# Weights laid out unit by unit in DRAM, one contiguous run per partition

## The diff under test

The host writes every large weight in the order in which the stage buffer holds it. Before, a partition's part of a unit came from DRAM as separate rows of the weight matrix: eight rows of 2 KB for `w_mod`, `w_in`, gate and up, rows of 4 KB for down, rows of 1 KB for three parts of `w_in`. After, it is one run of up to 16 KB; an expert's half is one run of 8 KB. The two units that were put together from three matrices with three loads each are one array with one load. The bytes, the buffers, the order of loads and all waits of the computing engines are the same; `landed` counts one load for each unit.

```diff
         def unit_source(l, name):
-            w = ins["w_in"][l]
-            if name == "q":
-                return [(0, 8 * QR, w[:, 0:QR], 8)]
...
-            if name[0] == "p":
-                c = slice(512 * int(name[1]), 512 * int(name[1]) + 512)
-                return [(0, 2048, ins["w_pa"][l][:, c], 4), (2048, 3072, ins["w_pb"][l][:, c], 2),
-                        (3072, 4096, ins["w_pc"][l][:, c], 2)]
...
+            return ins["unit_" + name][l]
...
                 def mod_source(g):
-                    return ins["w_mod"][l].rearrange("(k p) (g n) -> g p k n", p=P, n=512)[g]
+                    return ins["w_mod"][l, g]
...
-                    sp.dma_start(stage[:, n % RING, :].rearrange("p (k n) -> p k n", k=8),
-                                 mod_source(SEQS[l][p][1])).then_inc(s_stage[n % RING], 16)
+                    sp.dma_start(stage[:, n % RING, :], mod_source(SEQS[l][p][1])).then_inc(s_stage[n % RING], 16)
...
-                    parts = unit_source(l, name)
-                    for j, (a, b, src, k) in enumerate(parts):
-                        ins_ = sp.dma_start(stage[:, n % RING, a:b].rearrange("p (k n) -> p k n", k=k),
-                                            src.rearrange("(k p) n -> p k n", p=P))
-
-                        ins_.then_inc(s_stage[n % RING], 16)
-                gate, up, down = (ins[w][l].rearrange("e (k p) n -> e p k n", p=P)
-                                  for w in ("moe_w_gate", "moe_w_up", "moe_w_down"))
+                    sp.dma_start(stage[:, n % RING, 0:unit_width(l, name)], unit_source(l, name)).then_inc(s_stage[n % RING], 16)
+                gate, up, down = (ins[w][l] for w in ("moe_w_gate", "moe_w_up", "moe_w_down"))
...
-                        sp.dma_start(stage[:, i, half_at(half)].rearrange("p (k n) -> p k n", k=k // 2),
-                                     src[:, half * (k // 2):half * (k // 2) + k // 2]).then_inc((s_stage, s_second)[half][i], 16)
+                        sp.dma_start(stage[:, i, half_at(half)], src[:, half_at(half)]).then_inc((s_stage, s_second)[half][i], 16)
...
+    def by_partition(w):
+
+        return w.reshape(*w.shape[:-2], -1, P, w.shape[-1]).swapaxes(-3, -2)
+
+    def flat(w):
+        return c(w.reshape(*w.shape[:-2], -1))
...
+        "w_mod": c(by_partition(a["w_mod"]).reshape(DEPTH, P, KD, -1, 512).transpose(0, 3, 1, 2, 4).reshape(DEPTH, -1, P, KD * 512)),
+        **{k: flat(by_partition(a[k])) for k in ("moe_w_gate", "moe_w_up", "moe_w_down")},
```

More of the change, by code:

```diff
@@ L304, in unit_source @@
         def unit_source(l, name):
-            w = ins["w_in"][l]
-            if name == "q":
-                return [(0, 8 * QR, w[:, 0:QR], 8)]
[L308 to L318, removed]
-            if name[0] == "p":
-                c = slice(512 * int(name[1]), 512 * int(name[1]) + 512)
-                return [(0, 2048, ins["w_pa"][l][:, c], 4), (2048, 3072, ins["w_pb"][l][:, c], 2),
-                        (3072, 4096, ins["w_pc"][l][:, c], 2)]
[L323 to L326, removed]
+            return ins["unit_" + name][l]
         def unit_width(l, name):
-            return max(b for _, b, _, _ in unit_source(l, name))
+            return unit_source(l, name).shape[-1]
         block = ctx.enter_context(nc.Block())
@@ L428, in expert_at, with fetch_expert @@
                     return sp.value_load(order[0:1, bass.ds(e, 1)], min_val=0, max_val=NE - 1)
-                def fetch_expert(e, i, w, k, x):
-                    src = w[x] if isinstance(x, int) else w[bass.ds(x, 1)].rearrange("a p k n -> (a p) k n")
+                def fetch_expert(e, i, w, x):
+                    src = w[x] if isinstance(x, int) else w[bass.ds(x, 1)].rearrange("a p n -> (a p) n")
                     for half in range(2):
@@ L437, in fetch_expert @@
                             sp.wait_ge(s_lo, seq_unit(l, NSEQ - RING + i) + 1)
-                        sp.dma_start(stage[:, i, half_at(half)].rearrange("p (k n) -> p k n", k=k // 2),
-                                     src[:, half * (k // 2):half * (k // 2) + k // 2]).then_inc((s_stage, s_second)[half][i], 16)
-                fetch_expert(0, 0, gate, 8, 0)
-                fetch_expert(0, 1, up, 8, 0)
-                fetch_expert(0, 2, down, 4, 0)
+                        sp.dma_start(stage[:, i, half_at(half)], src[:, half_at(half)]).then_inc((s_stage, s_second)[half][i], 16)
+                fetch_expert(0, 0, gate, 0)
+                fetch_expert(0, 1, up, 0)
+                fetch_expert(0, 2, down, 0)
                 if l == 0:
@@ L446, in _ @@
                 x = expert_at(1)
-                fetch_expert(1, 0, gate, 8, x)
-                fetch_expert(1, 1, up, 8, x)
+                fetch_expert(1, 0, gate, x)
+                fetch_expert(1, 1, up, x)
                 with sp.Fori(2, NE) as e:
                     x = expert_at(e)
[L451 to L454, removed]
+                    fetch_expert(e, 0, gate, x)
+                    fetch_expert(e, 1, up, x)
+                    fetch_expert(e - 1, 2, down, expert_at(e - 1))
+                fetch_expert(NE - 1, 2, down, expert_at(NE - 1))
                 for name in NAMES:
@@ L465, in _ @@
                             sp.wait_ge(spare_dve(l), j * SPARE_DVE + 1)
-                            for i, (w, k) in enumerate(((gate, 8), (up, 8), (down, 4))):
-                                sp.dma_start(stage[:, i, :].rearrange("p (k n) -> p k n", k=k),
-                                             w[bass.ds(e, 1)].rearrange("a p k n -> (a p) k n")).then_inc(spare_loaded(l), 16)
+                            for i, w in enumerate((gate, up, down)):
+                                sp.dma_start(stage[:, i, :], w[bass.ds(e, 1)].rearrange("a p n -> (a p) n")).then_inc(spare_loaded(l), 16)
             for k in range(KD):
@@ L479, in landed @@
             for m in range(n % RING, n + 1, RING):
[L480 to L483, removed]
+                total += 16
             return s_stage[n % RING], total
@@ L2352, in host_layout @@
     c = np.ascontiguousarray
+    def by_partition(w):
+        return w.reshape(*w.shape[:-2], -1, P, w.shape[-1]).swapaxes(-3, -2)
+    def flat(w):
+        return c(w.reshape(*w.shape[:-2], -1))
+    w_in, units = by_partition(a["w_in"]), {}
+    for name, (s, e) in (("q", (0, QR)), ("kv", (OFF_KV, OFF_HY)), ("gm", (OFF_GM, OFF_GT)),
+                         *((f"hy{i}", (OFF_HY + 256 * i, OFF_HY + 256 * i + 256)) for i in range(3)),
+                         *((f"gt{h}{b}", (OFF_GT + D * b + 512 * h, OFF_GT + D * b + 512 * h + 512)) for h in range(2) for b in range(3))):
+        units[name] = flat(w_in[..., s:e])
+    for name in ("uq", "ukv"):
+        units[name] = flat(by_partition(a["w_" + name]))
+    for h in range(2):
+        n = slice(512 * h, 512 * h + 512)
+        units[f"p{h}"] = c(np.concatenate([flat(by_partition(a[w])[..., n]) for w in ("w_pa", "w_pb", "w_pc")], axis=-1))
+        units[f"out{h}"] = flat(by_partition(a["w_out"])[..., n])
     return {
+        **{"unit_" + name: units[name] for name in MIX_UNITS},
+        "w_mod": c(by_partition(a["w_mod"]).reshape(DEPTH, P, KD, -1, 512).transpose(0, 3, 1, 2, 4).reshape(DEPTH, -1, P, KD * 512)),
+        **{k: flat(by_partition(a[k])) for k in ("moe_w_gate", "moe_w_up", "moe_w_down")},
         "cT": c(np.stack([chunks(a["c"][0]), chunks(a["c_ctx"])], axis=-1)),
@@ L2362, in host_layout @@
         "ws": c(a["gm_ws"].transpose(0, 3, 1, 2)), "bs": c(np.repeat(a["gm_bs"].reshape(DEPTH, 2, 2, P).transpose(2, 0, 1, 3), P // 2, axis=0)),
-        **{k: a[k] for k in ("w_mod", "w_in", "w_uq", "w_ukv", "w_pa", "w_pb", "w_pc", "w_out",
-                             "moe_w_gate", "moe_w_up", "moe_w_down")},
     }
```

## What the kernel has to compute

```python
def moe_ffn(h, router_w, router_b, w_gate, w_up, w_down):
    ...
    for e in range(N_EXPERTS):
        hid = jax.nn.silu(h @ w_gate[e]) * (h @ w_up[e])
        out = out + comb[..., e:e + 1] * (hid @ w_down[e])
    return out

def reference(x, c, ctx, c_ctx, w_mod, ...):
    for l in range(DEPTH):
        mod = jnp.split((silu_c @ w_mod[l] + b_mod[l])[:, None, :], N_MOD, axis=-1)
        ...
        hc = modulate(xc, norm1_g[l], mod_c[0], mod_c[1])
        if last:
            k_c, v_c = context_kv(hc, lp)
        else:
            y_c, k_c, v_c = token_mixer(hc, lp, None, None)
            xc = xc + mod_c[2] * y_c
            xc = xc + mod_c[5] * moe_ffn(modulate(xc, norm2_g[l], mod_c[3], mod_c[4]), ...)
        h = modulate(x, norm1_g[l], mod[0], mod[1])
        y, _, _ = token_mixer(h, lp, rope, (k_c, v_c))
        x = x + mod[2] * y
        x = x + mod[5] * moe_ffn(modulate(x, norm2_g[l], mod[3], mod[4]), ...)
    return x
```

## Baseline

| what | value |
|---|---|
| time, median of 3 runs | 1659.87 us (1658.21 to 1662.22) |
| profiled execution | 1660.97 us, span 1659.1 us |
| TensorE busy | 1307.4 us (79%) |
| VectorE busy | 1119.5 us (67%) |
| ScalarE busy | 965.0 us (58%) |
| DMA moved | 322.68 MB in 149963 packets, mean 194 GB/s |
| main DMA queue, share of 16 engines | 53.0% |
| DMA on the chain that ended last | 18% |

### Its profile

The page is one execution under the profiler, slowest core; times in us unless marked ns, Lnnn a source line. Parts: engine busy times, 40 slices in busy tenths (PEclk is TensorE's granted clock), DMA queues, the critical chain, the costliest instruction groups (busy, mean ns, idle before and its releaser), DMA issues.

```text
span 1659.1 us, 36922 instructions
## 1 busy us (share of the span) xinstructions
PE 1307.4 (79%) x15913; PEld 950.1 (57%) x15950; DVE 1119.5 (67%) x1336; ACT 965.0 (58%) x1058; POOL 29.2 (2%) x31
## 2 busy tenths in 40 slices
PE   4697799799998758998887869577899756766675
PEld 2454344444444248988886435346788536666664
DVE  6645645536465387899997464657386478899993
ACT  4726433353443544888886465654464456888882
POOL 2300000000000000000000000000000000000000
PEclk9798899999999978999999878789899867888887
DMA  9321204025553030999996534217177415999992
GB/s 348 106 77 58 101 5 152 1 102 203 203 197 108 1 102 10 363 395 393 395 394 230 204 121 153 86 52 254 52 254 254 153 52 210 394 393 395 394 341 76
DMA packets 149963, 322.68 MB, mean 194 GB/s; under 512 B 4843, under 2 KB 18476, under 8 KB 149868
## 3 DMA queue, kind: packets, MB, share of 16 engines
q1 hardware_dynamic: 149180, 319.46, 53.0%
q0 software_dynamic: 688, 1.85, 0.3%
HBM read 320.24 MB, written 1.05 MB: 194 GB/s over the span
## 4 chain that ended last, share of the span: by engine, by line
PE 43%; DVE 20%; DMA 18%; ACT 12%; issue 4%; SPq 2%; DVEq 0%; ACTq 0%
PE banks L530 41%; DVE wlo L1594 12%; DMA stage<-in_moe_w_up 10%; DMA stage<-in_moe_w_gate 8%; ACT whi L1150 7%; ACT arena L1150 4%; DVE arena L1594 4%; PE banks L766 1%; ACT L1150 1%; DVE arena L1598 1%; ACT h L1150 1%; DVE arena L1602 1%; DMA stage<-in_w_mod 1%; DVE arena L1815 1%; PE banks L1116 1%
## 5 line engine op out<-in xcount | busy, mean ns | idle before, releaser
L1594 DVE TENSOR_TENSOR wlo<-stage,whi 128x2048 bf16<-128x2048 f32 (+3 forms) x264 | 673.6, 2577 | 149.4 <-ACT whi L1150 149.2
L530 PE MATMUL banks<-arena,whi 128*128 128x64 bf16 (+4 forms) x6650 | 527.7, 220 | 150.7 <-DVE wlo L1594 127.9
L1150 ACT ACTIVATE whi<-stage 128x2048 bf16<-128x2048 f32 (+3 forms) x264 | 559.5, 2134 | 68.8 <-DMA stage<-in_moe_w_gate 31.2
L530 PEld LDWEIGHTS banks<-arena,whi 128*128 128x128 bf16 x6656 | 439.0, 103 | 195.3 <-issue 103.9
L530 PE MATMUL banks<-arena,wlo 128*128 128x64 bf16 (+4 forms) x3325 | 485.8, 220 | 2.8 <-issue 2.7
L1150 ACT ACTIVATE arena<-banks 128x512 f32<-128x512 f32 (+7 forms) x351 | 174.1, 522 | 405.1 <-PE banks L530 288.8
L530 PEld LDWEIGHTS banks<-arena,wlo 128*128 128x128 bf16 x3328 | 333.4, 103 | 20.6 <-issue 4.4
L530 PE MATMUL banks<-h,whi 128*128 128x512 bf16 (+1 forms) x1232 | 297.7, 335 | 31.5 <-DVE h L1594 28.5
L530 PE MATMUL banks<-arena 128*128 128x128 bf16 (+8 forms) x1255 | 205.7, 324 | 57.2 <-DVE arena L1594 31.1
L530 PE MATMUL banks<-h,wlo 128*128 128x512 bf16 (+1 forms) x618 | 206.9, 335 | 0.1
L530 PEld LDWEIGHTS banks<-h,whi 128*128 128x128 bf16 x1248 | 121.3, 99 | 117.7 <-issue 19.1
(11 more groups left out here) (152 smaller groups left out, 905.3 us busy)
## 6 DMA issues: line engine op xcount, KB each, us to landing
stage<-in_moe_w_gate SPq DMA_DIRECT2D x64, 1024.0 KB, 11.5
stage<-in_moe_w_up SPq DMA_DIRECT2D x64, 1024.0 KB, 11.5
stage<-in_moe_w_down SPq DMA_DIRECT2D x64, 1024.0 KB, 11.1
stage<-in_w_mod SPq DMA_DIRECT2D x24, 2048.0 KB, 9.5
stage<-in_w_in SPq DMA_DIRECT2D x14, 2048.0 KB, 7.9
stage<-in_w_out SPq DMA_DIRECT2D x4, 2048.0 KB, 9.1
stage<-in_w_in SPq DMA_DIRECT2D x6, 1024.0 KB, 5.3
stage<-in_w_pa SPq DMA_DIRECT2D x4, 1024.0 KB, 5.1
```

The lines of the kernel that those rows point to most:

```text
L530: return nc.tensor.matmul(o, a, b, start=start, stop=stop)
L1150: return nc.scalar.activation(o, i, func, **kw)
L1594: return nc.vector.tensor_tensor(o, a, b, op)
```

## Timing with the edit

New time over old: 0.9844, so faster.

The changed kernel takes 1630.7 us (median of 4 runs, 1629.1 to 1632.17) beside 1659.41 us for the kernel before; the ratio is 0.9844, 95% interval 0.9819 to 0.987. The profiled execution took 1630.19 us, its span is 1628.4 us.

A forecast was written before the change was run, and what follows sets the result against it. The prediction took loads, by DMA rate, to bound both expert loops; gains of 8 (layer 0), 12 (layer 1) and 2 us (start) sum to 22 us, from 1660 to 1638 us, 8 times in 10 between 1629 and 1656.

The forecast's parts named there:

- That the loads bound the loops, and that it was rate and not latency: Both expert loops: loads set the 15.95 us period; DMA engines never idle, 6.30 MB at 394 GB/s is 16.0 us.
- The rate, 418 GB/s: Expert loops: 8 KB runs raise 394 GB/s by about 6% to some 418, an expert's load taking 15.05 us.
- the hint: First 50 us of the trace: many short packets moved 332 GB/s at 94% busy, the loop's longer ones 394.
- The count of packets: An expert's loads: 2656 packets before, 768 runs of 8 KB after.
- The term of layer 0, 8 us and at most 10: Layer 0's experts: about 11 periods on the DMA chain gain at most 10 us, taken as 8.
- the 0.90 us that VectorE's records left idle: Layer 0's loop: VectorE idles only 10.2 us of 180 us, or 0.90 us a period.
- That VectorE allows little more than this: Both expert loops: VectorE idles only 1.46 us a period in layer 1 and 0.90 us in layer 0.
- The term of layer 1, 12 us: Layer 1's experts: 14 periods gain 0.9 us each, 12 us.
- The start, 2 us, and nothing from the other weights: Start: perhaps 2 us gained; elsewhere TensorE and hand-overs between engines set the pace, so earlier weights are worth nothing.
- the 35 us that were put down to waits for loads: Start of the kernel: it waits for loads for about 35 us.
- The way to the other side: Expert loops: long runs cut the rate 3% to some 382 GB/s, 25 periods of 16.5 us, 1675 us; slower: chance 0.08.

## Review

### Why the prediction was right, and where its terms were off

The prediction was 1638 us, from 1629 to 1656, and the kernel took 1630.7 us. The direction and the mechanism held. The size did less well: the sum of the gains was 22 us, and 28.7 us were measured, 1.7 us from the lower end of the range. Two terms of the sum were too small, and a third can't be told from nothing in the time of the whole kernel.

**The cause.** Before the change the DMA engines are never idle in the experts of both layers (394 GB/s), and one expert's 6.29 MB set the pace. A packet costs an engine about 9.5 ns beside its bytes, the slope of the periods at 2, 4 and 8 KB a packet. The change cuts an expert's data packets from 2560 to 768, and 1792 x 9.5 ns over 16 engines is 1.06 us: the period of layer 1 went from 15.95 us to 14.90 us, and the rate from 394 to 422 GB/s. With the experts' weights in the new order but cut again into packets of 2 KB, all else being as after the change, the kernel took 1662.5 us (ratio 1.0035 to the kernel before) at 387 GB/s; with packets of 4 KB it took 1640.7 us (0.9902) at 410 GB/s. So it is the length of the packets, and not the order of the addresses, that made the gain. Whether the cost belongs to the packet itself or to the break between two runs in DRAM, the runs do not tell, as the two come together in all of them. The Trainium skill (DMA: Bandwidth & Descriptors, Why small descriptors are slow) has a fixed overhead of about 3 cycles a packet and 32 bytes of descriptor metadata for each DMA operation. At the 16 x 32 B x 850 MHz that it gives for the fabric this is an estimate of 3.5 ns and 1.2 ns, 4.7 ns together. The traces agree that a fixed cost exists, but it is 9.5 ns here, and at 2 KB it is 11% of an engine's time (3072 x 9.5 ns of 16.27 x 16 us).

**That the loads bound the loops, and that it was rate and not latency.** Right for the kernel before, in both layers. In layer 1 each period after the change still has one load, one rounding of 1.92 us and one subtraction of 2.30 us in its chain, and only the load shrank, from 11.66 to 10.47 us from issue to landing. In layer 0 the change moved the limit: VectorE sets the pace for the first seven of eleven periods.

**The rate, 418 GB/s.** It was taken as about 6% more, from the hint that the first 50 us, with short packets, moved 332 GB/s where the loop moved 394. Measured in the loops were 422 GB/s, 7%. The step was sound in kind, but that the size came so near was in part luck. The hint was weak, as those 50 us moved 332 GB/s after the change too; only the DMA engines' busy share there fell, from 0.94 to 0.86. The cost was a guess until runs with three lengths of packet laid it on one line. The count of packets was also mixed: 2656 before has the 96 small ones of an expert in it and 768 after has not, where 2656 and 864 are alike.

**The term of layer 0, 8 us and at most 10.** This is the term that was mis-sized: the experts of layer 0 became 12.9 us shorter (228.05 to 215.17 us). The count of about 11 periods was right: eleven periods took 175.4 us before and 162.7 us after, and these 12.7 us are nearly all of it. Too small was the gain in one period, put at no more than the 0.90 us that VectorE's records left idle, and it measured 1.16 us in the mean. Those records overlap, so the idle time in them is less than VectorE's room. The timeline of VectorE in layer 0 after the change shows it (start us, us, what):

```profile
754.97 2.28 DVE L1561 TENSOR_TENSOR wlo<-stage,whi 128x2048 bf16<-128x2048 f32 x1
757.17 0.58 DVE L1561 TENSOR_TENSOR arena<-arena 128x416 bf16<-128x416 f32 x1
757.68 0.58 DVE L2130 COPY arena<-banks 128x416 f32 x1
758.18 8.88 DVE L1561 TENSOR_TENSOR wlo<-stage,whi 128x2048 bf16<-128x2048 f32 x4
```

One split starts at 754.97 us and what follows it at 757.17 us, 2.20 us later; four in a row take 8.88 us, which is 3 x 2.20 + 2.28. So where they follow on each other they need 0.08 us less than their records say, up to 0.5 us less for the six of a period. What VectorE really needs is 14.71 us a period, and not 15.95 - 0.90 = 15.05 us. At that pace it ran for the first seven periods (713.55 to 816.58 us), while the DMA engines fetched at 422 GB/s, an expert in 14.91 us. So VectorE caught up with the loads by 0.2 us a period, and from about 817 us on the loads set the pace, at 14.91 us. The 7 x 0.2 = 1.4 us by which the loads must have been ahead when this began is an estimate; what gave them that lead was not tested. With only the experts' weights in the new layout the same copy repeats at 14.71 us for five periods and then at 14.91 us; with packets of 4 KB it does so at 14.71 us once, at 15.05 us once and then at 15.36 us.

That VectorE allows little more than this was right. With half of down's bytes left out, a sixth of an expert's, the period of layer 0 was 14.71 us all through and that of layer 1 fell from 14.90 to 14.21 us, with VectorE busy 40.0 of 40 us in both.

**The term of layer 1, 12 us.** Measured 13.8 us (245.68 to 231.90 us). Twelve steady periods went from 15.96 to 14.91 us, 12.6 us, and another 1.2 us were gained before the first of them; the prediction had 14 periods at 0.9 us. The gain in one period follows from the rate, 422 GB/s where 418 was taken.

**The start, 2 us, and nothing from the other weights.** The profiled execution after the change reached layer 0's experts 3.3 us earlier, but that is no measure: with the experts in packets of 2 KB, a kernel that has the same instructions up to there, they were reached at 655.9 us, with 4 KB at 662.6 us, and before the change at 663.9 us. TensorE's granted clock differed as well: from 100 to 350 us its mean was 0.95 in the first of these, 0.93 in the other two and 0.92 after the change. At the very start the traces do show something: an early step of VectorE on the chain (`modc`) began at 56.3 us before the change, at 55.2 us with the new layout for the experts alone, at 53.8 us with it for all other weights alone, and at 53.9 us after the change. Of the 35 us that were put down to waits for loads, the chain has 7.6 us as a load, and nearly all the rest as SyncE's issuing instructions. With the new layout for all weights but the experts' the kernel took 1654.35 us, ratio 0.9993 (0.998 to 1.0006) to the kernel before; with the new layout for the experts alone, 1633.16 us, ratio 0.9858 (0.983 to 0.9887). So the experts bring the gain, and what the start adds to the whole is within the noise: the 2 us are neither shown nor refuted.

**The way to the other side**, that long runs would read and write in a worse pattern and lose 3% of the rate, did not happen: the rate in layer 1's loop is mostly 414 to 430 GB/s in slices of 2 us, where it had swung between 384 and 414 GB/s with the two lengths of packet.

### What to carry to other kernels

Where a chain of waits returns to the same load in every period and the DMA engines have no pause, count the packets and not only the bytes: 2 KB gave 387 GB/s, 4 KB 410 and 8 KB 422, beside a limit for very long packets that is an estimate of 435 GB/s from these runs. Weights that the host can lay out as the buffer holds them should be written that way; for the weights outside the two saturated loops it was worth nothing that could be measured here. Before sizing the gain, find the next limit from the distance between the starts of an engine's instructions where they follow on each other, as the sum of its records can count more than the engine needs. And where two engines are near the limit, follow the period through the whole loop: in layer 0 VectorE ran at its own pace for seven periods before the loads set it for four.

### What the runs showed of the hardware

One core read 422 GB/s from HBM without a pause. Without the cost of its packets an expert's engine time is 14.90 x 16 - 768 x 0.0095 = 231.1 us, and 16 engines move 6.29 MB in a sixteenth of it at 435 GB/s, an estimate that reaches beyond the 8 KB packets of the loops (437 GB/s if the 96 small packets are taken to cost the same). The Trainium skill (DMA: Bandwidth & Descriptors, Where 436 GB/s comes from) has 16 ports x 32 B x 850 MHz = 435.2 GB/s as the ceiling of the fabric; the estimate from the runs comes out near that figure. The same section has about 358 GB/s a core, its half of what two cores share, as what binds for transfers between HBM and SBUF. The one core of this kernel, which ran alone, went 18% over it, and the section also has a single measurement of 425 GB/s, which agrees with the 422 here.

A packet of the hardware queue could be as long as a partition's run without being cut. One expert has 768 packets of 8 KB, one for each partition's run in a half. And from 250 to 300 us after the change, where three loads of 2 MB with runs of 16 KB fall, the queue has 432 packets, 128 and 16 small ones for each load (queue, packets, MB, share of 16 engines):

```profile
q1 hardware_dynamic: 432, 6.29, 33.9%
```

The busy share that the profile gives for saturated DMA engines went down as the packets grew, 105.1% at 2 KB, 102.6% at 4 KB and 101.3% at 8 KB, while the engines moved more: for such engines it tells that they are never idle, not how near they are to their best rate.
